# Holding back one weight transfer at the end of the first layer and moving half of another behind the last gathers

## The chip, the cores and the metric

The program runs on all 8 cores of one Trainium2 chip. Each core computes its own 48 of the 384 tokens, and the cores don't exchange data. The metric is the device time of the slowest core in microseconds; less is better.

## What is computed

The reference is one step of a two-layer backbone. Layer 0 mixes tokens with attention and pooling, layer 1 with a gated convolution; each layer then has a PEER channel mixer, which looks up 128 experts for each token. What matters here is this part:

```python
mp = jnp.split(jax.nn.silu(c_ctx) @ mod_w[l] + mod_b[l], 6, axis=-1)   # six modulation rows, ms alike from c
...
gb, gc, hh = jnp.split(h @ w_in, 3, axis=-1)        # convolution mixer of layer 1
...
s = jnp.einsum("nhpk,pek->nhpe", q, subkeys)        # q = h @ wq; top 16 of the sums give idx and gate g
act = jax.nn.gelu(jnp.einsum("nhed,nd->nhe", U[idx], xb), approximate=False)
return jnp.einsum("nhe,nhed->nd", g * act, V[idx])
...
xp = xp + mp[5] * peer(hp, ...)                     # the sixth modulation row gates PEER
y_prompt = rms_norm(xp, final_g)
```

## The kernel before

**Weights.** All large weights pass through SBUF once. The list `STREAM` gives their order; the blocks that this change touches are `hh` (a third of the convolution's input matrix), and `m1.5`, the modulation row that gates layer 1's PEER, last in the list. A modulation block, and each of `gc`, `hh`, `gb` and `c_out`, is a 1024x1024 matrix in two pieces of 2 MB, a 16 KB run in each of 128 partitions. SyncE issues the pieces in the order of the list. Ahead of each it waits until TensorE has used the piece that was in the same buffer (`ring_used`, line 362 and on). There are four ring buffers (`RINGB`), and at times three more in the gather buffers and one in `AREA_A`. All issues stand in one program order on SyncE, so a piece that waits holds back those behind it. The order from the end of layer 0 on is `gc`, `hh`, `gb`, `m1.4`, `c_out`, `m1.3`, four pieces `wq1.0` to `wq1.3`, and `m1.5`.

**Gathers.** PEER's work is a list of items, 50 in layer 0 (numbers 0 to 49) and 48 in layer 1 (50 to 97). For an item GpSimd issues one indirect DMA (line 418) that brings 128 rows of 8 KB, an expert's U and V side by side, into one of six buffers (`GBUF`). VectorE multiplies the U half with the token rows and sums (line 1200, "the item is dotted", semaphore `dots_made`). ScalarE makes gelu times gate and spreads it over a matrix (lines 911 to 913). TensorE multiplies that with the V half into the accumulator `ACC_BANK` (line 736, `v_used`). A gather waits until TensorE is done with the item six places before.

**Between the layers.** After item 49 the accumulator, times `m0.5`, goes onto `X`; then come the norm, `gc`, `hh`, `gb`, the convolution, `m1.4`, `c_out`, a norm with `m1.3`, and the queries from `wq1.0` (line 654), from which VectorE picks the first experts (line 1145). Only then can GpSimd issue the first gather of layer 1.

**m1.5.** Both pieces are fetched ahead of layer 1's gathers (the second goes into the buffer of `wq1.1`), multiplied beside items 14 and 18 of layer 1 (lines 433 for the bias, 457 for the weights), and copied into `M` by ScalarE beside item 22. After the last item VectorE runs

```python
dve.wait_ge(sem("v_used"), mine[-1] + 1)
taken(dve, f"m{l}.{GATE2}")
add_gated(ACC_BANK, GATE2).then_inc(sem("x_updated"), 1)
```

that is, the accumulator times `M` (line 980) and onto `X` (line 981). ScalarE's squares, a one-column matmul (line 515), the root on ScalarE, four short steps on VectorE, the scaling with the final gain (line 1216) and the store of the output follow.

Of the kernel before, what the change touches and what calls it, by code (L numbers as in the profile page):

```python
# [25 lines left out]
D = 1024  # L26
# [88 lines left out]

AREA = RING + SPARE
REFILL = PIECE0["hh"]
AREA_ITEM = ITEMS.index((0, PARTS - 1, 1, 3))
IN_AREA = PIECE0["m0.3"] + 1
OF_RING = PIECE0["gb"] + 1  # L120
# [33 lines left out]
for _name, _n in (("ident", P), ("row_kind", 2 * ROWS), ("pair", P), ("cos", 3 * HD), ("sin", 3 * HD), ("mask", 2),  # L154
# [20 lines left out]
CONV_AT = 44  # L175
BESIDE = [{("m1.0", 0): 6, ("m1.0", 1): 10, ("m1.1", 0): 15, ("m1.1", 1): 19, ("m0.5", 0): 24, ("m0.5", 1): 28,
           ("m1.2", 0): 47},
          {("m1.5", 0): 14, ("m1.5", 1): 18}]
TAKE_AT = [{14: "m1.0", 23: "m1.1", 32: "m0.5"}, {22: "m1.5"}]
ROW_TURN = {name: i for i, name in enumerate(("m0.1", "m0.4", "m1.1", "conv", "m1.4", "final"))}  # L180


# [18 lines left out]
def build_step(nc, x_all, x_own, weights, w_kv, w_pool, subkeys, cache_k, cache_v, par, small, qk_gain, table,  # L201
               peer_uv, y_own, k_own, v_own):
    ctx = ExitStack()
    with ctx:
# [5 lines left out]
        def sem(name):  # L210
            if name not in sems:
                sems[name] = ctx.enter_context(nc.semaphore(name))
            return sems[name]
# [95 lines left out]
        own_dve, own_act = sem("own_dve"), sem("own_act")  # L309
        ring_in = [sem(f"ring_in{i}") for i in range(AREA + 1)]  # L310
        gather_in = [sem(f"gather_in{i}") for i in range(GATHERS)]
        x_in = [sem(f"x_in{i}") for i in range(TILES)]
        bank_free = [sem(f"bank_free{i}") for i in range(2)]
        ring_used = sem("ring_used")

        def piece_buffer(n):
            b = BUFFER[n]
            if b < RING:
                return RINGB[:, b, :]
            if b == AREA:  # L320
                return AREA_A[:, :]
            at = spare_rows(b).start
            return GBUF[:, at:at + HELD, :].rearrange("p a b -> p (a b)")

        def half_rows(bank, half, cols=slice(None)):
            return PS[ROWS * half:ROWS * half + ROWS, bank, cols]
# [5 lines left out]
        def taken(eng, name):  # L332

            eng.wait_ge(bank_free[BLOCK_BANK[name]], BLOCK_USE[name] + 1)
# [20 lines left out]
        @block.sync  # L355
        def _(sp):
            for t in range(TILES):
                sp.dma_start(XA[:, t, :], x_all[t * P:t * P + P, :]).then_inc(x_in[t], 16)
            for n in range(PIECES):
                if n == PIECE0["kv"]:  # L360
                    sp.dma_start(TAB[:, TABLE_EARLY:], table[:, TABLE_EARLY:]).then_inc(sem("table_rest"), 16)
                if BEFORE[n] >= 0:
                    sp.wait_ge(ring_used, BEFORE[n] + 1)
                if n == IN_AREA:
                    sp.wait_ge(sem("probs_turned"), KB)
                if n >= REFILL and BUFFER[n] == AREA:
                    sp.wait_ge(sem("dots_made"), AREA_ITEM + 1)
                elif n >= REFILL and BUFFER[n] >= RING:
                    sp.wait_ge(sem("v_used"), last_item(BUFFER[n]) + 1)
                dst, src = piece_buffer(n), w_kv if n == PIECE0["kv"] else weights[n - (n > PIECE0["kv"]), :, :]  # L370
                sp.dma_start(dst[:, 0:src.shape[1]], src).then_inc(ring_in[BUFFER[n]], 16)
                if n == PIECE0["pool"]:

                    for dst, src in ((QKG[:, :, :], qk_gain), (KT[:, NALL:KEYS], cache_k), (VS[:, KB - 1, :], cache_v),
                                     (WPOOL[:, :, :], w_pool), (X[:, :], x_own), (SKT[:, :, :], subkeys)):
                        sp.dma_start(dst, src).then_inc(sem("operands_in"), 16)
            sp.wait_ge(sem("y_made"), 1)
            sp.dma_start(y_own, H[:, :]).then_inc(sem("out_done"), 16)
            sp.wait_ge(sem("out_done"), 16 * 3)
# [44 lines left out]
        def _(pe):  # L424
# [11 lines left out]
            def row_bank(name, v):  # L436

                if ROW_TURN[name]:
                    pe.wait_ge(sem("row_used"), ROW_TURN[name])
                spread(v, ROW_BANK).then_inc(sem("row_made"), 1)  # L440
# [22 lines left out]
            def modulation(name, between={}, pieces=(0, 1)):  # L463
                l, s = int(name[1]), int(name[3])
                if s in (SCALE1, SCALE2) and 0 in pieces:
                    row_bank(name, (V_N1 if s == SCALE1 else V_N2) + l)
                if name in QUARTERED:
                    quarter_block(name, V_MB + 6 * l + s, between=between)
                    spread_quarters(name)
                else:  # L470
                    wide_block(name, CONDX, bias=V_MB + 6 * l + s, between=between, pieces=pieces)

            def quarter_block(name, v, between={}, pieces=(0, 1)):

# [142 lines left out]
            for l in range(LAYERS):  # L617
# [97 lines left out]
                for i in mine:  # L715
# [23 lines left out]
                    for (name, piece), when in BESIDE[l].items():  # L739
                        if at == when:  # L740
                            modulation(name, pieces=(piece,))
            row_bank("final", V_FIN)
            pe.wait_ge(sem("indices_made"), PARTS * LAYERS)
            mean_square(3)

# [2 lines left out]
        def _(act):  # L748
# [89 lines left out]
            for l in range(LAYERS):  # L838
# [60 lines left out]
                for i in mine:  # L899
# [19 lines left out]
                    if at in TAKE_AT[l] and TAKE_AT[l][at][3] != str(SCALE1):  # L919
                        take_modulation(TAKE_AT[l][at])  # L920

            A.activation(NRM[:, 3, 9:10], NRM[:, 1, 9:10], ACT.Abs_reciprocal_sqrt)
            squares(3)

# [2 lines left out]
        def _(dve):  # L927
# [50 lines left out]
            def add_gated(bank, gate):  # L978

                own.do(V.tensor_tensor(TMP, PS[:, bank, :], M[:, gate, :], ALU.mult))  # L980
                return V.tensor_tensor(X[:, :], X[:, :], TMP, ALU.add)
# [177 lines left out]
            for l in range(LAYERS):  # L1159
                if l:  # L1160
                    norm(1, SHIFT1, SCALE1)
                    produced(dve, "hh")
                    taken(dve, "gc")
                    bank = BLOCK_BANK["hh"]
                    V.tensor_tensor(UC, PS[:, bank, :], GC, ALU.mult).then_inc(bank_free[bank], 1)

                    taken(dve, "hh")
                    dve.wait_ge(sem("row_used"), ROW_TURN["conv"] + 1)
                    dve.wait_ge(sem("u_moved"), 2)
                    own.mark(V.tensor_tensor(YC, PS[:, 3, :], CONVW[:, 0, :], ALU.mult))  # L1170
                    own.do(V.tensor_tensor(GC, UC, CONVW[:, 1, :], ALU.mult))
                    own.do(V.tensor_tensor(YC, YC, GC, ALU.add))
                    own.do(V.tensor_tensor(GC, PS[:, 4, :], CONVW[:, 2, :], ALU.mult))
                    own.do(V.tensor_tensor(YC, YC, GC, ALU.add))
                    taken(dve, "gb")
                    V.tensor_tensor(YC, YC, GB, ALU.mult).then_inc(sem("conv_made"), 1)
                    take_scale("m1.4")
                    produced(dve, "c_out")
                    bank = BLOCK_BANK["c_out"]
                    taken(dve, "m1.2")  # L1180
                    add_gated(bank, GATE1).then_inc(sem("x_updated"), 1)
                    dve.wait_ge(sem("x_updated"), 3)
                    V.sem_inc(bank_free[bank], 1)
                    norm(2, SHIFT2, SCALE2, late=True)
                else:
                    norm(0, SHIFT2, SCALE2, gain="m0.4", late=True)
                mine = MINE[l]
                for _ in picks(l, 0):
                    pass
                by_item(l, 0)  # L1190
                ahead = picks(l, 1)
                for _ in range(3):
                    next(ahead)
                for i in mine:
                    _, j, h, g = ITEMS[i]
                    at = i - mine[0]
                    dve.wait_ge(sem("xb_copied"), GROUPS * l + g + 1)
                    item_ready(dve, i)
                    rows = GBUF[:, i % GATHERS, 0:D]
                    V.tensor_tensor_reduce(out=rows, in0=rows, in1=XB[g][:, 0, :], scale=1.0, scalar=0.0, op0=ALU.mult,  # L1200
                                           op1=ALU.add, accum_out=DOT[:, i % GATHERS:i % GATHERS + 1]).then_inc(sem("dots_made"), 1)
                    for j in range(1, PARTS):
                        if at == PICKS_AT[j - 1][0]:
                            ahead = picks(l, j)
                        if at in PICKS_AT[j - 1]:
                            next(ahead, None)
                        if at == ITEMS_AT[j - 1]:
                            by_item(l, j)
                    if at in TAKE_AT[l] and TAKE_AT[l][at][3] == str(SCALE1):
                        take_scale(TAKE_AT[l][at])  # L1210
                dve.wait_ge(sem("v_used"), mine[-1] + 1)
                taken(dve, f"m{l}.{GATE2}")
                add_gated(ACC_BANK, GATE2).then_inc(sem("x_updated"), 1)
            variance(3)
            dve.wait_ge(sem("row_made"), ROW_TURN["final"] + 1)
            V.scalar_tensor_tensor(out=H[:, :], in0=X[:, :], scalar=NRM[:, 2, 0:1], in1=PS[:, ROW_BANK, :],
# [142 lines left out]
```

## Time and profile before

| | us |
|---|---|
| runs | 629.38, 630.24, 637.14 |
| median | 630.24 |
| profiled execution, span of its slowest core (5) | 628.6 |
| the same, slowest core's span and what lies around it | about 630.2 |
| DMA moved by that core | 200.43 MB, mean 319 GB/s |

The page's span runs from a core's first instruction to its last. The runs' time holds some 1.6 us more, by the difference of the median and this span. Busy shares of the slowest core are PE 69%, DVE 40%, ACT 26% and POOL 17%. The rows are times from the start of the span; a number in square brackets behind an instruction is the idle time before it and what ended that.

### The profile page before, as it was taken

What the parts mean: (1) busy time and instruction counts of PE and PEld (TensorE: products, weight loads), DVE (VectorE), ACT (ScalarE), POOL (GpSimd) and SP (SyncE); (2) the same over time, 40 slices, a digit from 0 to 9 for tenths busy, and PEclk for the clock granted to TensorE, in tenths of its full rate; (3) what the DMA queues carried; (4) which work ended last, traced back from release to release, by engine and by line L of the source; (5) the groups of instructions that cost most, each with busy time, mean ns of one, the idle gap of its engine ahead of it and who ended that gap; (6) DMA issues with size and microseconds to landing.
All of it is one profiled execution on the core that took longest, in us unless ns stands there. A gap on an engine that the chain in (4) does not pass through costs nothing.

```text
span 628.6 us, 5096 instructions; the slowest of 8 cores (618.8 to 628.6 us)
## 1 busy us (share of the span) xinstructions
PE 433.7 (69%) x1753; PEld 143.7 (23%) x1753; DVE 251.8 (40%) x750; ACT 163.2 (26%) x435; POOL 109.1 (17%) x116
## 2 busy tenths in 40 slices
PE   0979989786685566384466838998746848666664
PEld 0427443343131011021001103233321302110000
DVE  0320441254742445372343112212565556674334
ACT  4111241132431321230222113001414332422223
POOL 0012000003222223132133000000032332433210
PEclk9988768786686777577555679998976857956556
DMA  8999999999999999999999999999969899999992
GB/s 240 337 328 332 335 331 340 340 328 320 324 330 336 327 339 337 328 322 331 336 331 334 326 339 335 322 344 327 317 194 320 303 308 336 338 344 336 330 343 85
DMA packets 22668, 200.43 MB, mean 319 GB/s; under 512 B 2666, under 2 KB 3274, under 8 KB 4338
## 3 DMA queue, kind: packets, MB, share of 16 engines
q0 software_dynamic: 14112, 102.77, 49.9%
q1 hardware_dynamic: 8064, 97.06, 45.3%
q10 hardware_dynamic: 466, 0.27, 0.3%
q8 instruction: 14, 0.23, 0.1%
q14 instruction: 12, 0.10, 0.0%
HBM read 199.78 MB, written 0.31 MB: 318 GB/s over the span
## 4 chain that ended last, share of the span: by engine, by line
DMA 44%; PE 33%; issue 8%; DVE 7%; ACT 5%; POOL 1%; SPq 1%; DVEq 0%; POOLq 0%; ACTq 0%
DMA GBUF<-peer_uv,IDX 37%; PE PS L457 12%; PE PS L736 7%; DMA RINGB<-weights 5%; DVE GBUF L1200 3%; DMA GBUF<-peer_uv,NEAR_IDX 2%; PE PS L654 2%; PE PS L547 2%; PE PS L433 2%; PE PS L490 1%; PE PS L565 1%; POOL GBUF L418 1%; PE PS L684 1%; ACT AREA_D L913 1%; ACT GEL L912 1%
## 5 line engine op out<-in xcount | busy, mean ns | idle before, releaser
L736 PE MATMUL PS<-GBUF,AREA_D 128*64 128x512 f32 x392 | 158.8, 915 | 133.7 <-ACT AREA_D L913 128.7
L418 POOL DMA_INDIRECT GBUF<-peer_uv,IDX x96 | 100.3, 1045 | 435.1 <-PE PS L736 217.9
L1200 DVE CUSTOM_DVE_ANT_0 GBUF<-GBUF,AREA_A 128x1024 f32<-128x1024 f32 x64 | 78.0, 1224 | 86.2 <-DMA GBUF<-peer_uv,IDX 86.1
L736 PEld LDWEIGHTS PS<-GBUF,AREA_D 128*64 128x64 f32 x392 | 27.6, 182 | 248.5 <-ACT AREA_D L913 224.4
L911 ACT ACTIVATE GEL<-DOT 128x1 f32<-128x1 f32 x98 | 19.7, 201 | 236.7 <-DVE DOT L1200 236.3
L457 PE MATMUL PS<-RINGB,CONDX 128*64 128x512 f32 x192 | 53.9, 710 | 1.6 <-DMA RINGB<-weights 1.6
L1200 DVE CUSTOM_DVE_ANT_0 GBUF<-GBUF,AREA_B 128x1024 f32<-128x1024 f32 x16 | 19.6, 1225 | 52.6 <-DMA GBUF<-peer_uv,IDX 52.6
L913 ACT ACTIVATE AREA_D<-TAB,GEL 128x64 f32<-128x64 f32 x98 | 34.1, 348 | 3.2
L1200 DVE CUSTOM_DVE_ANT_0 GBUF<-GBUF,AREA_C 128x1024 f32<-128x1024 f32 x16 | 19.6, 1226 | 35.7 <-DMA GBUF<-peer_uv,IDX 35.7
L912 ACT ACTIVATE GEL<-GEL,GATE 128x1 f32<-128x1 f32 x96 | 28.3, 294 | 3.1
L457 PEld LDWEIGHTS PS<-RINGB,CONDX 128*64 128x64 f32 x192 | 15.9, 167 | 42.7 <-issue 40.1
L433 PE MATMUL PS<-PAR,TAB 40*64 40x512 f32 x68 | 23.3, 797 | 0.0
L457 PE MATMUL PS<-RINGB,HT 128*64 128x512 f32 x96 | 22.2, 612 | 1.4 <-ACT HT L778 1.4
L654 PE MATMUL PS<-GBUF,HT 128*64 128x256 f32 x128 | 21.4, 508 | 1.4 <-ACT HT L778 1.4
L684 PE MATMUL PS<-H,EXPAND 64*128 64x512 f32 x52 | 18.6, 800 | 5.3 <-ACT AREA_A L877 5.3
L457 PE MATMUL PS<-GBUF,CONDX 128*64 128x512 f32 x80 | 19.4, 635 | 0.0
L654 PE MATMUL PS<-RINGB,HT 128*64 128x256 f32 x128 | 17.0, 425 | 0.0
L527 PE MATMUL PS<-TAB,AREA_A 128*128 128x128 f32 x24 | 4.4, 366 | 17.2 <-DVE AREA_A L988 17.2
L862 ACT ACTIVATE AREA_C<-PS 128x256 f32<-128x256 f32 x8 | 3.1, 383 | 50.5 <-PE PS L654 28.9
L1141 DVE TENSOR_TENSOR AREA_D<-PS,TAB 128x448 f32<-128x448 f32 (+1 forms) x8 | 4.7, 590 | 28.1 <-PE PS L693 28.1
L654 PEld LDWEIGHTS PS<-GBUF,HT 128*64 128x64 f32 x128 | 11.8, 182 | 10.1 <-issue 5.0
L954 DVE COPY ROW<-PS 128x512 f32<-128x512 f32 x4 | 2.8, 688 | 28.1 <-PE PS L457 28.1
(199 smaller groups left out, 433.2 us busy)
## 6 DMA issues: line engine op xcount, KB each, us to landing
RINGB<-weights SPq DMA_DIRECT2D x27, 2048.0 KB, 25.7
GBUF<-weights SPq DMA_DIRECT2D x14, 2048.0 KB, 23.9
AREA_A<-weights SPq DMA_DIRECT2D x3, 2048.0 KB, 17.5
AREA_A<-x_all SPq DMA_DIRECT2D x3, 512.0 KB, 8.3
GBUF<-peer_uv,IDX POOLq DMA_INDIRECT x96, 14.6
RINGB<-w_kv SPq DMA_DIRECT2D x1, 1024.0 KB, 36.4
TAB<-table SPq DMA_DIRECT2D x1, 895.5 KB, 33.6
WPOOL<-w_pool SPq DMA_DIRECT2D x1, 256.0 KB, 34.2
```

What stands on the lines that cost most here:

```text
L418: pool.indirect_dma_start(out=GBUF[:, i % GATHERS, :], out_offset=None, in_=peer_uv, in_offset=bass.IndirectOffsetOnAxis(ap=rows, axis=0))\
L433: ins = T.matmul(half_rows(bank, half), pick, PAR[:, :], start=True, stop=stop, tile_position=(0, ROWS * half))
L457: ins = T.matmul(half_rows(bank, half), lhs[:, k, :], piece_buffer(n)[:, at:at + HALF], start=bias is None and k == 0, stop=k == KC - 1, t ...
L490: ins = T.matmul(PS[QROWS * q:QROWS * (q + 1), bank, 0:QW], CONDX[:, k, PICK:ROWS], piece_buffer(n)[:, at:at + QW], start=False, stop=k == ...
L547: ins = T.matmul(PS[:, 4 + t, 0:256], HF[:, k, t * P:t * P + P], piece_buffer(n)[:, at:at + 256], start=k == 0, stop=k == KC - 1)
L654: ins = T.matmul(half_rows(BLOCK_BANK[name], half, slice(0, 2 * P)), HT[:, k, :], piece_buffer(n)[:, at:at + 2 * P], start=k == 0, stop=k ...
L684: ins = T.matmul(PS[:, 3 + half, :], EXPAND[T0:T0 + ROWS, g * P:g * P + P], H[T0:T0 + ROWS, :], start=True, stop=True, tile_position=(T0, 0))
L736: ins = T.matmul(half_rows(ACC_BANK, half), WM[:, i % GATHERS, :], GBUF[:, i % GATHERS, c0:c0 + HALF], start=at == 0, stop=i == mine[-1], ...
L911: own.do(A.activation(GEL[:, s:s + 1], DOT[:, s:s + 1], ACT.Gelu))
L912: own.do(A.activation(GEL[:, s:s + 1], GEL[:, s:s + 1], ACT.Copy, scale=gate))
L913: A.activation(WM[:, s, :], band, ACT.Copy, scale=GEL[:, s:s + 1]).then_inc(sem("weights_made"), 1)
L1200: V.tensor_tensor_reduce(out=rows, in0=rows, in1=XB[g][:, 0, :], scale=1.0, scalar=0.0, op0=ALU.mult, op1=ALU.add, accum_out=DOT[:, i % GA ...
```

## The change

The first piece of `hh` waits in addition until `dots_made` says that items up to 47 are dotted (before: up to 45, for the buffer's sake). `m1.5`'s second piece is no longer fetched behind `wq1.3`: SyncE waits until item 94 (the fourth from last) is dotted and then issues it in four parts of 512 KB, 4 KB in each partition, each with a semaphore of its own. TensorE no longer multiplies it beside item 18, but after the last item and the row of the final gain, part by part. The result is not copied into `M`. After the last item ScalarE copies the accumulator into `TMP`, and VectorE multiplies `TMP` with `m1.5`'s PSUM bank and adds that to `X`. Layer 0 keeps its own end.

```diff
+HELD_BACK = LAST0 - 2
+TAIL = PIECES - 1
+TAIL_ITEM = len(ITEMS) - 4
...
-          {("m1.5", 0): 14, ("m1.5", 1): 18}]
-TAKE_AT = [{14: "m1.0", 23: "m1.1", 32: "m0.5"}, {22: "m1.5"}]
+          {("m1.5", 0): 14}]
+TAKE_AT = [{14: "m1.0", 23: "m1.1", 32: "m0.5"}, {}]
...
+                if n == REFILL:
+                    sp.wait_ge(sem("dots_made"), HELD_BACK + 1)
...
+                if n == TAIL:
+                    sp.wait_ge(sem("dots_made"), TAIL_ITEM + 1)
+                    for kk in range(KH):
+                        rows = slice(kk * D, (kk + 1) * D)
+                        sp.dma_start(dst[:, rows], src[:, rows]).then_inc(tail_in[kk], 16)
+                    continue
...
+            def last_piece(name):
+                bank = BLOCK_BANK[name]
+                for kk in range(KH):
+                    pe.wait_ge(tail_in[kk], 16)
+                    for half in range(2):
+                        at = kk * D + half * HALF
+                        ins = T.matmul(half_rows(bank, half), CONDX[:, KH + kk, :], piece_buffer(TAIL)[:, at:at + HALF],
+                                       start=False, stop=kk == KH - 1, tile_position=(0, ROWS * half))
+                ins.then_inc(ring_used, 1)
...
             row_bank("final", V_FIN)
+            last_piece("m1.5")
             pe.wait_ge(sem("indices_made"), PARTS * LAYERS)
             mean_square(3)
...
+            act.wait_ge(sem("v_used"), len(ITEMS))
+            A.activation(TMP, PS[:, ACC_BANK, :], ACT.Copy).then_inc(sem("acc_copied"), 1)
             A.activation(NRM[:, 3, 9:10], NRM[:, 1, 9:10], ACT.Abs_reciprocal_sqrt)
             squares(3)
...
+                if l:
+                    dve.wait_ge(sem("acc_copied"), 1)
+                    produced(dve, "m1.5")
+                    own.do(V.tensor_tensor(TMP, PS[:, BLOCK_BANK["m1.5"], :], TMP, ALU.mult))
+                    V.tensor_tensor(X[:, :], X[:, :], TMP, ALU.add).then_inc(sem("x_updated"), 1)
+                else:
...
```

## Rows read from the trace of the kernel before

**Rows 1.** The page: the span, and the DMA rate in 40 slices of 15.7 us
```profile
span 628.6 us, 5096 instructions; the slowest of 8 cores (618.8 to 628.6 us)
...
GB/s 240 337 328 332 335 331 340 340 328 320 324 330 336 327 339 337 328 322 331 336 331 334 326 339 335 322 344 327 317 194 320 303 308 336 338 344 336 330 343 85
```

**Rows 2.** The view of the cores: span and mean granted clock
```profile
core 1: 627.2 us, clock 0.772
...
core 5: 628.6 us, clock 0.733
```

**Rows 3.** Busy time by stretch: PE, PEld, DVE, ACT, POOL, granted clock, DMA share, GB/s
```profile
456.00:460.00 4.00, 3.10 (x16) 1.76 (x18) 2.35 (x12) 0.85 (x1) 0.83 (x1) 0.67 0.11 45
460.00:464.00 4.00, 2.74 (x22) 1.45 (x18) 3.56 (x25) 0.00 (x0) 2.92 (x5) 0.90 0.46 141
...
616.00:620.00 4.00, 3.02 (x10) 0.42 (x8) 1.66 (x4) 1.85 (x7) 0.00 (x0) 0.50 0.01 6
```

**Rows 4.** The timeline at the end of layer 0: start, duration, engine, line
```profile
346.48 0.33 SPq L371 DMA_DIRECT2D AREA_A<-weights  x1
...
353.19 1.23 DVE L1200 CUSTOM_DVE_ANT_0 GBUF<-GBUF,AREA_C 128x1024 f32<-128x1024 f32 x1 [3.59 <-DMA GBUF<-peer_uv,IDX]
...
357.33 1.97 PE L433 MATMUL PS<-PAR,TAB 40*64 40x512 f32 x4
...
359.23 4.91 PE L457 MATMUL PS<-RINGB,CONDX 128*64 128x512 f32 x16
...
362.76 1.23 DVE L1200 CUSTOM_DVE_ANT_0 GBUF<-GBUF,AREA_B 128x1024 f32<-128x1024 f32 x1 [8.34 <-DMA GBUF<-peer_uv,IDX]
...
372.57 1.23 DVE L1200 CUSTOM_DVE_ANT_0 GBUF<-GBUF,AREA_B 128x1024 f32<-128x1024 f32 x1 [8.58 <-DMA GBUF<-peer_uv,IDX]
...
376.82 0.69 DVE L980 TENSOR_TENSOR AREA_D<-PS,M 128x512 f32<-128x512 f32 x1 [3.02 <-PE PS L736]
```

**Rows 5.** DMA queues, 346.48 to 372.4: packets, MB, share (q0 gathers, q1 weights)
```profile
q1 hardware_dynamic: 410, 6.06, 66.5%
q0 software_dynamic: 381, 2.70, 34.5%
```

**Rows 6.** The weights' queue in 349.4 to 350.4
```profile
q1 hardware_dynamic: 1, 0.02, 7.3%
```

**Rows 7.** DMA issues at 398.05 (m1.3, second) and 404.4 (wq1.0): us to landing
```profile
GBUF<-weights SPq DMA_DIRECT2D x1, 2048.0 KB, 24.6
...
GBUF<-weights SPq DMA_DIRECT2D x1, 2048.0 KB, 25.0
```

**Rows 8.** The timeline: the users of these two pieces, and layer 1's first gather
```profile
429.93 3.60 PE L457 MATMUL PS<-GBUF,CONDX 128*64 128x512 f32 x16
...
436.37 5.36 PE L654 MATMUL PS<-GBUF,HT 128*64 128x256 f32 x32 [0.69 <-ACT HT L778]
...
459.17 0.94 POOL L418 DMA_INDIRECT GBUF<-peer_uv,IDX  x1 [114.49 <-DVE IDX L1145]
```

**Rows 9.** The timeline at the end: items 94 and 97, and what follows
```profile
608.44 1.22 DVE L1200 CUSTOM_DVE_ANT_0 GBUF<-GBUF,AREA_C 128x1024 f32<-128x1024 f32 x1 [1.49 <-DMA GBUF<-peer_uv,IDX]
...
617.64 1.22 DVE L1200 CUSTOM_DVE_ANT_0 GBUF<-GBUF,AREA_B 128x1024 f32<-128x1024 f32 x1 [1.22 <-DMA GBUF<-peer_uv,IDX]
...
619.87 1.73 PE L736 MATMUL PS<-GBUF,AREA_D 128*64 128x512 f32 x4 [0.48 <-ACT AREA_D L913]
...
621.53 1.07 PE L433 MATMUL PS<-PAR,TAB 40*64 40x512 f32 x4
621.65 0.69 DVE L980 TENSOR_TENSOR AREA_D<-PS,M 128x512 f32<-128x512 f32 x1 [2.77 <-PE PS L736]
```

**Rows 10.** The gathers' queue in 610 to 617
```profile
q0 software_dynamic: 327, 2.29, 78.7%
```

**Rows 11.** The timeline beside item 14 of layer 1: m1.5's first piece
```profile
519.06 1.97 PE L433 MATMUL PS<-PAR,TAB 40*64 40x512 f32 x4
520.96 5.96 PE L457 MATMUL PS<-RINGB,CONDX 128*64 128x512 f32 x16
```

More of the change, by code:

```diff
@@ L311, in build_step @@
         gather_in = [sem(f"gather_in{i}") for i in range(GATHERS)]
+        tail_in = [sem(f"tail_in{i}") for i in range(KH)]
         x_in = [sem(f"x_in{i}") for i in range(TILES)]
@@ L1210, in _ @@
                         take_scale(TAKE_AT[l][at])
-                dve.wait_ge(sem("v_used"), mine[-1] + 1)
-                taken(dve, f"m{l}.{GATE2}")
-                add_gated(ACC_BANK, GATE2).then_inc(sem("x_updated"), 1)
+                if l:
[4 more added lines that the diff above has]
+                else:
+                    dve.wait_ge(sem("v_used"), mine[-1] + 1)
+                    taken(dve, f"m{l}.{GATE2}")
+                    add_gated(ACC_BANK, GATE2).then_inc(sem("x_updated"), 1)
             variance(3)
```

## The prediction

> **What bounds the kernel now.** I read the page's rates by slice first. The core moves 320 to 344 GB/s in nearly every slice [rows 1], so over most of the span the kernel is bound by its transfers, and removing work from an engine brings nothing there. The bytes stay the same in this change. So the places to look at are those where the transfers pause, and where the order of the bytes makes somebody wait. The slices show two pauses besides the start: 194 GB/s in the 30th and 85 in the last [rows 1]. The table by stretch places them: the DMA share falls to 0.11 in 456 to 460 and 0.46 in 460 to 464, and it is 0.01 in 616 to 620 [rows 3]. The first pause is the hand-over between the layers: all weights are in, and the first gather is issued only at 459.17, when VectorE has its indices [rows 8]. The second is the end of the work behind the last gather: its dot starts at 617.64 and the span ends at 628.6, 11.0 us later [rows 1, 9].
>
> The timeline then shows what the order of bytes does at the end of layer 0. The first piece of hh is issued at 346.48. The dots of items 47, 48 and 49 start at 353.19, 362.76 and 372.57, each having waited for its gather [rows 4]. From 346.48 to 372.4 the gathers' queue moved 2.70 MB and the weights' queue 6.06 MB [rows 5], 8.76 MB in 25.9 us or 338 GB/s. Alone at that rate the gathers would have been through in 2.70/0.338 = 8.0 us, near 354.5. The weights take two thirds of the engines' time and the last gather comes some 15 us late.
>
> **Part 1: hh held back.** Item 47 would come without competition. Its share of 2.70 MB lands near 351 (its dot was at 353.19, and the first weight bytes show only in 349.4 to 350.4 [rows 4, 6]), so it is dotted near 352.4 and hh is issued then, 6 us later than now. The first weight bytes came 3.3 us after the issue or a little more, with 1 packet in 349.4 to 350.4 [rows 4, 6]; so they come near 356.0. By then the gathers are all but through, and item 49 lands near 357.5. TensorE is now the later one: item 47 ends at about 355.2, the bias row and the first piece of m1.2 stand behind it with 364.14 - 357.33 = 6.8 us [rows 4], so to 362.0, then items 48 and 49 at some 1.1 us each at full clock. The accumulator is ready near 364.3 instead of 376.82 [rows 4]: 12.5 us earlier. Behind the waiting hh on SyncE stand hh's second piece, gb and all the rest of the list. hh's second is now issued at 352.13 at the earliest and moves by about 1 us; gb waits for TensorE anyway.
>
> How much of these 12.5 us reaches the first gather of layer 1? The chain between the layers needs weights, which come at the rate of the transfers, and no bytes are saved before it. From each piece's issue and time to landing I took its slack against its first use. It shrinks along the list, and is least at two pieces: the second of m1.3 lands at 398.05 + 24.6 = 422.65 and is used at 429.93, a slack of 7.3; wq1.0 lands at 404.4 + 25.0 = 429.4 and is used at 436.37, a slack of 7.0 [rows 7, 8]. If the weights kept their times, the chain could move up by 7.0 and would then wait for them. They lose a little: the gathers are through near 354.5 and the first weight byte comes near 356.0, so 1.5 us of transfer are lost. Its bounds are 0, if slow engines still have gather packets then, and 3.3, the whole delay from issue to first byte. That leaves 7.0 - 1.5 = **5.5 us** (3.7 to 7.0). TensorE, which never waits long for weights now, would wait for them at m1.3 or wq1.0.
>
> **Part 2: the hand-over.** By moving m1.5's second piece away, 2.1 MB or 6.2 us at 338 GB/s, the weights' stream ends near 451 to 452 instead of 456 to 458. With the first gather issued at 459.17 - 5.5 = 453.7, nothing is left for it to share with. Had the piece stayed, the gathers would have met its last 2 to 4 us. So this removal pays for itself only by keeping the 5.5 us whole; in the kernel before it lay in the pause, free of charge [rows 3]. The gather phase itself (158.5 us from the first issue to the last dot [rows 8, 9]) is a matter of 50 MB at the transfers' rate, and I take it as unchanged; the 16 matmuls and the copy that leave it lie beside transfers and give nothing (0 to 1 us, since the DMA queue can run short where TensorE is late).
>
> **Part 3: the end.** Times here are those of before, to be shifted by the 5.5. Item 94 is dotted at 609.7 [rows 9]; four issues follow, and the first weight bytes come 3.3 to 3.6 us later, near 613.3. In 610 to 617 the gathers still had 2.29 MB to move [rows 10]; at 338 GB/s 1.15 MB of it are left at 613.3, 3.4 us of work. The parts have 4 KB in a partition, against 8 KB rows of the gathers and 16 KB of whole pieces. With whole pieces the packets of the two queues were about equal in number, 410 against 381, and the bytes went by packet size [rows 5]. Going by numbers, 4 KB parts get a third and the gathers two thirds: 3.4 us become 5.1, **2 us** more with what the latest engine adds. The bounds are 0 (gathers ahead in the rings) and 6.2 (the whole piece ahead of them).
>
> The Trainium skill ("DMA: Bandwidth & Descriptors", section "Queues, rings and completion order") says that each DMA engine takes turns between its queues packet by packet. By that rule the smaller parts lose, as I have taken it; by the split of the bytes in rows 5 alone the gathers would be three times slower and the term 6.2. The same page's section "Bandwidth" asks for transfers of at least 1 MiB for three quarters of the peak; 512 KB parts would then come later than I reckon, which the next paragraph's margin absorbs.
>
> Behind item 97 TensorE runs, in its own order, the bias row of the final gain (4 instructions) and then the 16 of the last piece, and the gate on VectorE now waits for all of these, where it waited only for item 97. Before, this row ran beside the gate [rows 9]. The cost depends on the clock. At 2.4 GHz it is 1.07 + 3.60 = 4.7 us [rows 8, 9]. The same 20 instructions, begun right behind an item at 1.2 GHz, took 6.8 us beside item 47 and 7.9 beside item 14 of layer 1 [rows 4, 11]; the clock rose midway. Before, the last three items came within 9.2 us and the clock was up by 621.5 [rows 9]; with gathers stretched they come further apart, TensorE is less busy, and a low clock is likelier. I take **6.5 us**. The last part of the piece lands near 613.3 + (1.15 + 2.1)/0.338 = 622.9 plus 2, and is wanted at 623.7 + 2 + 4 = 629.5: 4.5 us of cover. ScalarE's copy of the accumulator (0.6) and its table load lie beside the matmuls, and VectorE's product and sum are as before. The end grows by 2 + 6.5 = **8.5 us** (4.7 to 14).
>
> **The sum.** -5.5 + 8.5 = +3.0. The profiled execution is 628.6 plus 1.6 around it, 630.2, the median of the runs. Forecast: **633.2**, no change by the 2% (12.6 us) that a measurement of this kernel can tell.
>
> **Rivals.**
> *Weights don't bind (faster).* If the weights' stream loses nothing and comes a little sooner, say because no gather shares the engines after 357, the slack is 10, the first gather is issued at 449, and the stream is through at 451. Then the first part brings about 9, and with the clock already up at the end (4.7 + 1.5) the sum is -3: 627. For it: core 1, with a span of 627.2 [rows 2], may have more slack, and the metric is the slowest core. Against: rows 7 and 8, in the core that ends last. Chance 0.2.
> *The last gathers starve (slower).* The place is the last three gathers, and the mechanism the one of rows 4, weights ahead of gathers. If the tail piece gets its two thirds in spite of its 4 KB, gather 97 lands 6 us late and TensorE works at 1.2 GHz for longer (7.9): 6.2 + 7.9 - 5.5 = +8.6, 639. It outweighs the gain from a delay of some 3 us on, given the 6.5. For it: two thirds is what the queue took before. Against: the packet numbers of rows 5. Chance 0.15.
> *The hold does nothing.* If the gathers' lateness is not the weights' doing, or the hold's pause eats the slack (4 us or more before the first weight byte), the first part is worth 0 to 1.5 and only the end is left: 637 to 639. Against: items are dotted 9.6 and 9.8 us apart right after hh's first bytes [rows 4, 6], while the last three of layer 1, with no weights beside them, need 9.2 us together [rows 9]. Chance 0.1.
> *My own case*, 630 to 636.5: 0.5. The remaining 0.05 is for an end of both gains and losses beyond these.
>
> **How the numbers follow.** The range takes in the rivals on both sides, since neither alone may be left out for 0.8: 625 to 640. Over 2% slower (above 642.8) needs the starving, no gain at the front and a slow clock together: 0.03. Over 2% faster (below 617.6) would need the end to cost nothing and all 12.5 us of part 1: 0.01.
>
> **What the profile after would show.** Right: dots of items 48 and 49 some 3 us apart and line 980 of layer 0 near 364; TensorE (457 or 654) waiting for a weight DMA near 420 to 425; layer 1's first gather near 453.7; the DMA pause between the layers shorter; items 95 to 97 about 4 us apart; 20 matmul instructions between item 97 and the gate, 6 to 7 us, with no wait for a part. Wrong: first gather near 449 (weights didn't bind) or 458 (the hold bought nothing); item 97 landing at the old distance behind item 94, 9.2 us, or over 14; TensorE waiting for the fourth part at the end, which would say that the 4.5 us of cover is not there.

## The result, and the profile after

| | before | changed |
|---|---|---|
| median of 20 runs, us | 634.25 (626.28 to 641.08) | 632.71 (628.93 to 636.11) |
| span of the slowest core in the profiled execution | 628.6 | 630.7 |

The ratio is 1.0053, 95% interval 1.003 to 1.0077: 0.5% slower, below the 2% bound, where +0.5% (633.2 against 630.2) was forecast. The ratio leaves out disturbed executions, of which before had more; that is why its median stands above the changed kernel's.

The page of the changed kernel, first the span and the rates by slice. They answer to [rows 1].

```profile
span 630.7 us, 5100 instructions; the slowest of 8 cores (621.3 to 630.7 us)
...
GB/s 243 347 323 324 331 339 338 342 328 329 337 337 335 339 324 328 341 347 308 337 328 327 323 338 326 339 326 338 232 304 332 322 335 336 331 336 333 338 276 17
```

The pause between the layers has moved one slice forward and is shallower: 232 is its lowest slice, where before had 194. The last two slices hold 276 and 17 instead of 343 and 85: the transfers end in the 39th and the engines' work behind them is longer.

The end of layer 0, from the timeline of core 4, the slowest, answers to [rows 4].

```profile
349.96 1.22 DVE L1227 CUSTOM_DVE_ANT_0 GBUF<-GBUF,AREA_C 128x1024 f32<-128x1024 f32 x1 [1.71 <-DMA GBUF<-peer_uv,IDX]
...
351.27 0.33 SPq L384 DMA_DIRECT2D AREA_A<-weights  x1
...
353.45 1.23 DVE L1227 CUSTOM_DVE_ANT_0 GBUF<-GBUF,AREA_B 128x1024 f32<-128x1024 f32 x1 [2.27 <-DMA GBUF<-peer_uv,IDX]
...
354.56 3.65 PE L470 MATMUL PS<-RINGB,CONDX 128*64 128x512 f32 x16
...
358.95 1.23 DVE L1227 CUSTOM_DVE_ANT_0 GBUF<-GBUF,AREA_B 128x1024 f32<-128x1024 f32 x1 [4.26 <-DMA GBUF<-peer_uv,IDX]
...
362.31 0.69 DVE L1007 TENSOR_TENSOR AREA_D<-PS,M 128x512 f32<-128x512 f32 x1 [2.12 <-PE PS L760]
```

Items 47, 48 and 49 are dotted 3.5 and 5.5 us apart where they were 9.6 and 9.8, hh is issued as item 47's dot ends, and layer 0's gate starts at 362.31 instead of 376.82. The DMA queues say how soon hh's bytes came, in 352.2 to 353.2 (packets, MB, share; q1 holds the weights).

```profile
q0 software_dynamic: 33, 0.22, 66.5%
q1 hardware_dynamic: 4, 0.07, 39.4%
```

The first packets come 0.9 to 1.9 us behind the issue at 351.27, and not 3.3 as read from [rows 4, 6]. The gathers still take 66.5% of the engines' time there, but when hh is issued only 0.76 MB of them are left, where before had 2.70 MB [rows 5]. Read in steps of 0.4 us, the delay is 0.8 to 3.2 us over the eight cores, where the cores of before have 3.2 to 4.0. Between the layers TensorE now waits for weights. From the waits of 362 to 451 (in total, times, longest), and the second line from the timeline:

```profile
PE PS L470 <- DMA GBUF<-weights: 2.9, 1, 2.9
...
420.78 5.35 PE L470 MATMUL PS<-GBUF,CONDX 128*64 128x512 f32 x16 [2.85 <-DMA GBUF<-weights]
```

This is m1.3's second piece, the one whose slack was read from [rows 7, 8]. Before, no matmul between layer 0's gate and the first gather waited for weights in any core; now they do in all eight. The busy time by stretch (columns as in [rows 3]) shows what is left of the pause before the first gather:

```profile
448.00:450.00 2.00, 2.00 (x12) 1.10 (x13) 1.47 (x5) 0.00 (x0) 0.00 (x0) 0.60 0.29 119
450.00:452.00 2.00, 2.00 (x12) 1.17 (x10) 1.90 (x12) 0.00 (x0) 1.61 (x2) 0.54 0.16 45
452.00:454.00 2.00, 1.70 (x16) 0.86 (x12) 1.86 (x15) 0.25 (x1) 1.39 (x3) 1.00 0.84 221
```

The end, from the timeline, answers to [rows 9].

```profile
599.03 1.23 DVE L1227 CUSTOM_DVE_ANT_0 GBUF<-GBUF,AREA_C 128x1024 f32<-128x1024 f32 x1 [1.55 <-DMA GBUF<-peer_uv,IDX]
...
600.34 2.27 SPq L382 DMA_DIRECT2D RINGB<-weights  x4
...
611.09 1.22 DVE L1227 CUSTOM_DVE_ANT_0 GBUF<-GBUF,AREA_B 128x1024 f32<-128x1024 f32 x1 [3.54 <-DMA GBUF<-peer_uv,IDX]
...
613.33 1.98 PE L760 MATMUL PS<-GBUF,AREA_D 128*64 128x512 f32 x4 [2.80 <-ACT AREA_D L938]
615.23 1.97 PE L446 MATMUL PS<-PAR,TAB 40*64 40x512 f32 x4
...
617.13 6.30 PE L493 MATMUL PS<-RINGB,CONDX 128*64 128x512 f32 x16
...
623.55 0.69 DVE L1242 TENSOR_TENSOR AREA_D<-PS,AREA_D 128x512 f32<-128x512 f32 x1 [11.23 <-PE PS L493]
```

Items 94 and 97 are 12.06 us apart instead of 9.20. The gate starts 12.46 us behind the last dot instead of 4.01, and in between TensorE runs the row and the 16 instructions without a wait.

One core is one sample, and the slowest one is another core in each execution. So the same starts were read in the timelines of all eight cores and averaged. These means carry the comparisons below. "To item 94" is from the first gather to item 94's dot, "end" from item 97's dot to the final scaling.

| us, mean of 8 cores | layer 0's gate | first gather | to item 94 | 94 to 97 | end | final scaling at |
|---|---|---|---|---|---|---|
| before | 374.5 | 456.9 | 146.4 | 8.8 | 7.7 | 619.8 |
| changed | 361.4 | 448.7 | 147.5 | 11.1 | 15.7 | 623.0 |
| difference (of the unrounded means) | -13.1 | -8.1 | +1.0 | +2.4 | +8.0 | +3.2 |

### The profile page after: what moved, and what is told of

It reads as the page before. It is cut to its first block, busy times and chain, and to the rows that moved or that the text cites. A ratio compares the mean times of both kernels' runs of the same rounds, so it can differ in the third digit from the quotient of the medians.

```text
span 630.7 us, 5100 instructions; the slowest of 8 cores (621.3 to 630.7 us)
## 1 busy us (share of the span) xinstructions
PE 423.6 (67%) x1753; PEld 139.5 (22%) x1753; DVE 252.1 (40%) x750; ACT 163.4 (26%) x435; POOL 110.3 (17%) x116
## 4 chain that ended last, share of the span: by engine, by line
DMA 54%; PE 23%; DVE 9%; issue 7%; ACT 6%; SPq 1%; POOL 1%; DVEq 0%; POOLq 0%; ACTq 0%
DMA GBUF<-peer_uv,IDX 33%; DMA GBUF<-peer_uv,NEAR_IDX 7%; PE PS L470 6%; PE PS L760 6%; DMA GBUF<-weights 6%; DMA RINGB<-weights 5%; DMA AREA_A<-weights 4%; DVE GBUF L1227 4%; PE PS L678 2%; PE PS L571 2%; PE PS L446 1%; PE PS L493 1%; ACT AREA_D L938 1%; ACT GEL L937 1%; PE PS L708 1%
## 5 line engine op out<-in xcount | busy, mean ns | idle before, releaser
L470 PE MATMUL PS<-RINGB,CONDX 128*64 128x512 f32 x176 | 47.0, 681 | 1.7 <-DMA RINGB<-weights 1.7
L470 PEld LDWEIGHTS PS<-RINGB,CONDX 128*64 128x64 f32 x176 | 13.9, 160 | 37.4 <-issue 34.8
L678 PE MATMUL PS<-GBUF,HT 128*64 128x256 f32 x128 | 19.0, 463 | 1.4 <-ACT HT L803 1.4
```

Source lines behind the costliest of these rows:

```text
L470: ins = T.matmul(half_rows(bank, half), lhs[:, k, :], piece_buffer(n)[:, at:at + HALF], start=bias is None and k == 0, stop=k == KC - 1, t ...
L678: ins = T.matmul(half_rows(BLOCK_BANK[name], half, slice(0, 2 * P)), HT[:, k, :], piece_buffer(n)[:, at:at + 2 * P], start=k == 0, stop=k ...
```

## The experiments

The theory (A) is that of the prediction: the hold moves the hand-over up until the weights' arrival bounds it, and the end pays for the moved piece twice, in gathers slowed by it and in TensorE's work. Kernels sent together ran on one chip. The kernel before was profiled only beside the first result, and positions shift between chips: the same changed kernel has layer 0's gate at 361.4, 361.1 and 356.2. So positions are best compared within one table, and with before the distances between two starts. In the tables all times are means of 8 cores of one profiled execution, as above; ratios are to before, with intervals.

### The two parts alone, less weight, and the changed kernel again

**The hold alone.**

```diff
 (kernel before)
+                if n == REFILL:
+                    sp.wait_ge(sem("dots_made"), HELD_BACK + 1)      # HELD_BACK = LAST0 - 2
```

> The kernel before with the hold of hh alone; m1.5 is fetched, multiplied and copied as before. Theory A (the terms add, the hand-over is bound by the weights' arrival): layer 1's first gather is issued about 8 us earlier, near 449 as in the changed kernel, but m1.5's second piece is then still in transfer for 2 to 3 us of the gathers' start. The end stays as before (gate some 3.8 us behind the last dot). Sum -8 + 2.5 = -5.5 us: 0.991 of before. Rival B (the two parts need each other): the second piece fills the pause and takes from the gathers all that the hold gives, 1.000.

**The tail alone.**

```diff
 (changed kernel)
-                if n == REFILL:
-                    sp.wait_ge(sem("dots_made"), HELD_BACK + 1)
```

> The changed kernel without the hold of hh. Theory A: fetching m1.5's second piece last brings nothing at the front, because it lay in the pause before the first gather, which is set by VectorE's indices; the end grows by about 10.4 us (2.4 on the last gathers, 8.0 on TensorE): 1.016 of before, first gather at the time of before. Rival B: the free pause lets the first gathers land sooner and half of the cost at the end comes back, 1.008.

**Less weight between the layers.**

```diff
 (changed kernel)
-                sp.dma_start(dst[:, 0:src.shape[1]], src).then_inc(ring_in[BUFFER[n]], 16)
+                wide = HALF // 2 if n == PIECE0["gb"] + 1 else src.shape[1]
+                sp.dma_start(dst[:, 0:wide], src[:, 0:wide]).then_inc(ring_in[BUFFER[n]], 16)
```

> The changed kernel with gb's second piece fetched only in its first 256 of 4096 columns (TensorE multiplies whatever the buffer holds there, so that part of the convolution's gate is not computed). This takes 2 MB, about 5.8 us, out of the weights' stream between the layers and leaves all instructions. Theory A (weights' arrival bounds the hand-over): TensorE's waits for weights between the layers, about 5 us in all, go away, layer 1's first gather is issued 4 to 5 us earlier than in the changed kernel, time 0.998 of before. Rival C (the chain of engines bounds it): first gather within 1 us of the changed kernel's, 1.005.

**The changed kernel again**, unedited.

> The changed kernel as it is, on the chip of the other three, as their base: 1.005 of before; first gather near 449, TensorE's wait for weights between the layers about 5 us in all, last three gathers 2.4 us longer, gate 11.8 us behind the start of the last dot against 3.8.

| | ratio | layer 0's gate | first gather | waits for weights | to item 94 | 94 to 97 | end | final scaling at |
|---|---|---|---|---|---|---|---|---|
| hold alone | 0.9824 (0.9787 to 0.9862) | 360.2 | 447.7 | 3.1 | 149.9 | 8.9 | 8.1 | 614.5 |
| tail alone | 1.0158 (1.0118 to 1.0198) | 374.6 | 460.3 | 0.0 | 146.1 | 11.1 | 15.9 | 633.5 |
| short gb | 0.9924 (0.9893 to 0.9955) | 359.6 | 445.0 | 0.2 | 146.7 | 11.3 | 15.8 | 618.9 |
| changed again | 0.9964 (0.9937 to 0.999) | 361.1 | 449.6 | 2.3 | 146.4 | 11.4 | 16.0 | 623.3 |

The columns separate cleanly. The hold alone sets layer 0's gate (360.2 and 361.1 with it, 374.6 without) and the first gather; the tail alone sets the last two stretches (+2.3 and +8.2). Without the hold and with the piece moved away, nothing comes back at the front: rival B of the tail run is out. The pause before the first gather is then simply empty, as the busy time by stretch of its slowest core shows (columns as in [rows 3]); that core's first gather is issued at 466.26.

```profile
461.00:463.00 2.00, 1.13 (x4) 0.30 (x4) 0.00 (x0) 0.77 (x2) 0.00 (x0) 1.00 0.02 4
463.00:465.00 2.00, 1.42 (x6) 0.80 (x8) 0.36 (x1) 0.52 (x1) 0.00 (x0) 0.59 0.00 0
465.00:467.00 2.00, 2.00 (x14) 1.17 (x12) 1.90 (x10) 0.00 (x0) 0.74 (x1) 0.55 0.00 0
```

With the hold alone m1.5's second piece fills that pause, and the DMA share (the figure before the last) never drops:

```profile
444.00:448.00 4.00, 2.26 (x8) 0.60 (x8) 1.71 (x7) 1.81 (x4) 0.00 (x0) 1.00 0.96 324
448.00:450.00 2.00, 1.43 (x8) 0.83 (x10) 0.75 (x2) 0.52 (x1) 0.00 (x0) 0.76 1.06 340
450.00:452.00 2.00, 2.00 (x12) 1.19 (x10) 1.93 (x13) 0.00 (x0) 0.94 (x1) 0.50 0.86 287
```

What this costs the gathers is the column "to item 94": 149.9 against 146.4 in the changed kernel on the same chip, 3.5 us (the prediction had 2 to 4, the expectation 2.5). The figure is loose: this column differs by 2 us between executions of the changed kernel, and the hold alone has 147.2 in its second execution, 0.8 above before. So moving the piece buys 1 to 3.5 us in the gathers and pays 2.4 + 8 at the end. The hold alone beats both kernels, with a ratio of 0.9824; against the changed kernel beside it that is 1.4% or 8.8 us, and the last column gives the same 8.8. Theory A had 0.991 of before: right in direction and place, and too small by nearly 1%.

Short gb tells what bounds the hand-over. The 2 MB less changed no instruction of the engines. The waits for weights fell from 2.3 to 0.2 and the first gather came 4.6 us sooner (4 to 5 expected). The ratio fell by 0.4% against 0.7% expected. But 1.5 of the 4.6 us are there already at layer 0's gate (359.6 against 361.1), where gb's second piece is not yet in play, so only 3.1 are the missing bytes' doing. They divide by core. The six cores of the changed kernel that waited for weights (0 to 3, 6, 7) go from 88.6 to 84.6 us between the gate and the first gather; cores 4 and 5, which waited for none, from 88.4 to 87.8. Theory A holds in the six, and rival C, that the chain of engines bounds it, in the two. Core 5 is the slowest of that execution: its TensorE ran m1.2's 16 instructions at 1.2 GHz, in 6.19 us, and its gate came at 367.11.

The changed kernel itself measured 0.9964 here, and 1.0053 at first. Each lies outside the other's interval, so the sign differs between the two sets. The means say where the difference lies. The tail run has before's front, and its first gather comes 85.7 us behind layer 0's gate, against 82.3 in before's profile, with no wait for weights in either. In two stretches of 10 us each, from 10 to 32 us behind the gate, its cores show a mean granted clock of 0.81 to 0.99, where before's show 0.95 to 1.00. A slower chain is hidden behind the weights once the hold is in, and not before; the last experiment below shows such a case core by core. Between these two runs of one chip the hold is worth 460.3 - 449.6 = 10.7 us, against 8.1 between the first two profiles. These 2.6 us are about half of the 5.6 between the two ratios; the rest is open, and the clock was not varied by itself.

### The end taken apart

The base is the changed kernel once more.

> The changed kernel again, as the base of the three others on this chip. Between 0.996 and 1.005 of before, as the two earlier measurements on two chips were; last three gathers 11.1 to 11.4 us from dot to dot, final scaling 15.7 to 16.0 us behind the start of the last dot.

**The tail piece in one transfer.**

```diff
 (changed kernel)
-                    for kk in range(KH):
-                        rows = slice(kk * D, (kk + 1) * D)
-                        sp.dma_start(dst[:, rows], src[:, rows]).then_inc(tail_in[kk], 16)
+                    sp.dma_start(dst[:, 0:PIECE], src).then_inc(tail_in[0], 16)
...
+                pe.wait_ge(tail_in[0], 16)
                 for kk in range(KH):
-                    pe.wait_ge(tail_in[kk], 16)
...
```

> The changed kernel with m1.5's second piece fetched as one transfer, 16 KB in each partition, in place of four parts of 4 KB. Theory D (the queues take turns by packets, so bytes go by packet size): the last gathers get one third instead of two thirds of the engines; items 94 to 97 take 3 to 4 us longer than in the changed kernel, about 14.5 to 15 us in all, and the whole moves by as much, +3.5 us. Rival E (the share doesn't depend on the packet's size): within 1 us of the changed kernel, 11.1 to 11.4 us.

**The final row made early.**

```diff
 (changed kernel)
-            row_bank("final", V_FIN)
+                    if l and at == 32:
+                        row_bank("final", V_FIN)
             last_piece("m1.5")
```

> The changed kernel with the bias row of the final gain made on TensorE beside item 32 of layer 1 instead of behind the last item. Theory A (the end is bound by TensorE's order and not by the arrival of the parts): the final scaling comes 1.5 to 2 us sooner behind the last dot, 13.9 to 14.3 us. Rival F (the last part's arrival decides): no change, 15.7 to 16.0, and TensorE waits for a weight transfer there.

**Half of the last product.**

```diff
 (changed kernel, in last_piece)
                     pe.wait_ge(tail_in[kk], 16)
+                    if 0 < kk < KH - 1:
+                        continue
```

> The changed kernel with only the first and the fourth part of m1.5's second piece multiplied (the two in between are fetched and left out of the product). 8 of the 16 matmul instructions are gone. Theory A (TensorE bound, clock mostly at 1.2 GHz there): 3.0 to 3.5 us less between the last dot and the final scaling, about 12.5 us. Rival F (arrival of the fourth part): less than 1 us, and a wait for a weight transfer ahead of the last matmuls. If the part lands near 4.5 us ahead of its use, as the prediction reckoned, no such wait shows.

| | ratio | first gather | to item 94 | 94 to 97 | end | final scaling at |
|---|---|---|---|---|---|---|
| base | 1.002 (0.9986 to 1.0054) | 444.0 | 145.6 | 10.9 | 16.0 | 616.5 |
| one transfer | 1.0063 (0.9997 to 1.0129) | 443.1 | 145.6 | 15.7 | 15.9 | 620.4 |
| row early | 1.0024 (0.9967 to 1.008) | 445.1 | 144.9 | 11.9 | 12.8 | 614.6 |
| half product | 1.0044 (0.9984 to 1.0105) | 443.6 | 145.4 | 11.4 | 13.6 | 614.0 |

The ratios are too wide to rank these; the stretches aren't. With one transfer the last three gathers take 4.8 us longer than the base, and nothing else moves. Two rows of each timeline show it for the slowest core, the dots of items 96 and 97, first one transfer and then the base:

```profile
600.42 1.23 DVE L1225 CUSTOM_DVE_ANT_0 GBUF<-GBUF,AREA_B 128x1024 f32<-128x1024 f32 x1 [2.85 <-DMA GBUF<-peer_uv,IDX]
608.34 1.23 DVE L1225 CUSTOM_DVE_ANT_0 GBUF<-GBUF,AREA_B 128x1024 f32<-128x1024 f32 x1 [6.68 <-DMA GBUF<-peer_uv,IDX]
```

```profile
599.60 1.23 DVE L1227 CUSTOM_DVE_ANT_0 GBUF<-GBUF,AREA_B 128x1024 f32<-128x1024 f32 x1 [1.58 <-DMA GBUF<-peer_uv,IDX]
603.98 1.23 DVE L1227 CUSTOM_DVE_ANT_0 GBUF<-GBUF,AREA_B 128x1024 f32<-128x1024 f32 x1 [3.15 <-DMA GBUF<-peer_uv,IDX]
```

Item 97's dot comes 7.9 us behind item 96's where the gather meets 16 KB packets, and 4.4 where it meets 4 KB ones. The number of transfers was changed along with the packets. What the two queues moved while both were busy decides between these: one transfer (core 6, 599 to 603), then the base (core 7, 598.5 to 600.5).

```profile
q1 hardware_dynamic: 56, 0.92, 63.7%
q0 software_dynamic: 53, 0.43, 41.7%
```

```profile
q0 software_dynamic: 63, 0.48, 69.6%
q1 hardware_dynamic: 50, 0.20, 30.4%
```

The numbers of packets are nearly equal in both, and the bytes follow the packets' size: the gathers keep a third beside 16 KB packets and two thirds beside 4 KB ones. So the size of the packets sets what a competing queue loses (theory D, rival E is out). By the rule of the Trainium skill ("DMA: Bandwidth & Descriptors", section "Queues, rings and completion order"), that each DMA engine goes round its queues by packets, this is what should come out, and the trace agrees: +4.8 us for fourfold packets. The same page's section "Bandwidth" asks for at least 1 MiB in a DMA for three quarters of the peak; a loss by the 512 KB parts, issued back to back, didn't show. In 602 to 612 of the changed kernel (core 4; packets, MB, share) the 4 KB packets moved 1.99 MB in 54.0% of the engines' time and the gathers 1.34 MB in 38.7%, 3.7 against 3.5 MB for the whole of it:

```profile
q1 hardware_dynamic: 542, 1.99, 54.0%
q0 software_dynamic: 194, 1.34, 38.7%
```

The early row saved 3.2 us of the end where 1.5 to 2 were expected, and the half product 2.4 where 3.0 to 3.5 were. The reason is TensorE's clock, visible in its timelines. Early row, slowest core:

```profile
609.24 1.98 PE L760 MATMUL PS<-GBUF,AREA_D 128*64 128x512 f32 x4 [2.40 <-ACT AREA_D L939]
611.00 4.94 PE L493 MATMUL PS<-RINGB,CONDX 128*64 128x512 f32 x16
```

Half product, slowest core:

```profile
607.80 1.97 PE L446 MATMUL PS<-PAR,TAB 40*64 40x512 f32 x4
609.70 3.68 PE L495 MATMUL PS<-RINGB,CONDX 128*64 128x512 f32 x8
```

Eight instructions take 3.68 us at 1.2 GHz, and did so in seven of the eight cores. In most cores the clock rises to 2.4 GHz only in the second half of the sixteen (in core 4 of the first changed execution the granted clock is 0.50 up to 622 and 1.00 from 623, and they began at 617.13). So what is cut away is mostly the fast half: 5.95 - 3.68 = 2.3 us in a typical core. With the row gone, the sixteen took 4.1 to 5.6 us (mean 4.9) and not the base's 5.2 to 6.2 (mean 5.9): that is 1.0 of the 3.2 us, and the row itself 1.9. Why they met the rise so early isn't shown. In no run did the last matmuls wait for a part (rival F is out).

### How long to hold

The base is the hold alone again; the two others change one constant of it.

> The kernel before with the hold at item 47, m1.5 as before; the base of the two others and a second measurement of the version that was the fastest so far: 0.982 to 0.990 of before (the two parts' difference between chips so far was 0.9 per cent).

```diff
-HELD_BACK = LAST0 - 2
+HELD_BACK = LAST0 - 3
```

> The same with the hold ended one item earlier, when item 46 is dotted (before the change: 45). Theory A (the hand-over is bound by the weights' arrival, so layer 0's end has some 4 us to spare): layer 0's end comes 2 to 4 us later, because weights share with the last gather, and layer 1's first gather stays within 1 us; time within 0.3 per cent of the hold at 47. Rival C (the chain of engines decides): first gather and time 2 to 4 us later, +0.5 per cent.

```diff
-HELD_BACK = LAST0 - 2
+HELD_BACK = LAST0
```

> The same with the hold ended only when item 49, the last of layer 0, is dotted. Theory A: layer 0's end is as with the hold at 47 (near 360), but the weights' stream starts 5 to 6 us later and the transfers pause for that; TensorE's waits for weights between the layers grow by about as much, layer 1's first gather comes 5 to 6 us later, time +0.8 to +0.9 per cent. Rival C (the chain decides and weights have slack): the same time as with the hold at 47.

| | ratio | layer 0's gate | first gather | waits for weights | to item 94 | final scaling at |
|---|---|---|---|---|---|---|
| until item 47 | 0.9876 (0.9841 to 0.9911) | 356.3 | 443.6 | 2.3 | 147.2 | 607.9 |
| until item 46 | 0.9953 (0.9911 to 0.9995) | 362.3 | 446.0 | 0.0 | 145.0 | 608.2 |
| until item 49 | 0.9941 (0.9911 to 0.9972) | 356.2 | 447.6 | 2.6 | 147.5 | 612.4 |

One item less costs 6.0 us at layer 0's gate, of which 2.4 reach the first gather; the waits for weights are gone. So neither theory is whole: 3.6 us are absorbed, as A says, and the rest arrives, as C says. At the hold until 46 the chain is the later of the two again. The hold until 49 keeps the gate and moves the first gather by 4.0 (5 to 6 expected): the weights start late, and the DMA engines stand still for it, as the stretches of its slowest core show.

```profile
350.00:352.00 2.00, 2.00 (x10) 0.50 (x10) 1.20 (x2) 0.70 (x3) 0.00 (x0) 0.81 0.33 139
352.00:354.00 2.00, 2.00 (x10) 0.58 (x8) 1.23 (x2) 0.37 (x3) 0.00 (x0) 0.81 0.00 0
354.00:356.00 2.00, 2.00 (x10) 0.65 (x8) 0.00 (x0) 0.62 (x2) 0.00 (x0) 0.81 0.10 25
```

The means hide two kinds of core. For the first 40 us behind the gate six cores of this run (0 to 3, 6, 7) had a granted clock near 0.81, as this one, and needed 4.38 us for 16 instructions that take 3.60 at 2.4 GHz; in the hold until 47 two cores did (4, 5). Cores at such a clock need 91.1 us from the gate to the first gather here and 90.6 with the hold until 47: the slow chain hides the late weights. Cores at a clock near 1.00 need 92.2 (cores 4, 5, with waits for weights of 6.6 and 8.3 us) and 86.2 (waits 3.0 in the mean). There the late start costs 6.0 us, as theory A has it, and its rival holds in the others. Item 47 is the best of the three holds, and the hold alone is the fastest version, measured twice: 0.9824 and 0.9876. For the hold until 46 the profiled execution gives 0.3 us and the runs 0.8%; that gap stays open.

## Why the prediction was right, and where its terms were off

- **The sum** was +3.0, the measured ratio gives +3.3, and the mean of the cores +3.2. It was closer than its terms deserve: the front was 2.6 us too small, and the misses at the end and in the gather phase add to 2.9 the other way. It was also luck in the chip: the two other measurements of the changed kernel, 0.9964 and 1.002, are -2.3 and +1.3 us.
- **End of layer 0:** 12.5 us sooner predicted, 13.1 measured. The tail run, where this stays at 374.6, shows that the hold does it. The inner step was wrong: in core 4 item 49 landed last, and not TensorE behind m1.2. TensorE's row and 16 instructions took 1.08 and 3.65 us at 2.4 GHz, where I had carried over 6.8, and item 49 was dotted 7.7 us behind hh's issue, where I had it land after 5.1. The two misses nearly cancel. Where the clock stayed at 1.2 GHz (core 3, 1.97 and 6.16 us) TensorE was last as predicted, and the gate came at 366.42.
- **First gather:** 5.5 predicted, 8.1 measured. The mechanism, slack against the weights' arrival, was right for most cores: the waits at m1.3 appeared, and short gb removed them. The sign given for being wrong, a first gather near 449, nearly came (450.08 in core 4) although TensorE waited 2.85 us for weights; the time alone couldn't tell the two apart. The 1.5 us deducted for a transfer pause was the step that failed. I took the 3.3 us from issue to first byte out of a stretch with 2.70 MB of gathers still to come; with 0.76 MB left, weights came within 1 to 2 us. The 7.0 was also read in one core. The least slack of each core of before, read in the same way, runs from 4.7 to 10.7, and its mean is 8.1, what was measured.
- **m1.5's second piece at the front:** free in the pause before, 2 to 4 us of sharing had it stayed. The hold alone shows 3.5 and, in its second execution, 0.8 against before.
- **Gather phase:** taken as unchanged, measured +1.0. In the changed kernel's second and third execution it is 146.4 and 145.6, so this is scatter.
- **Last gathers:** 2 predicted, 2.4 measured (2.1 to 3.1 in the other runs with four parts, against 8.8). Turns by packets, one third against two, were shown by the packet numbers of the one-transfer run and its base.
- **TensorE at the end:** 6.5 predicted, 8.0 to 8.3 measured. The term was mis-sized. The work began at 1.2 GHz in all eight cores (the row took 1.97 us in each), so in place of an average over 4.7, 6.8 and 7.9 [rows 4, 8, 9, 11] the last should have been taken. The cover for the fourth part was larger than the 4.5 us reckoned (where 623.7 + 2 + 4 is 629.7 and not 629.5): in core 4 the weights are through near 614 and the last four instructions begin near 622.3.
- **Rivals:** "the hold does nothing" is out by the hold alone. Starving came true only when the packets were made four times as large. "Weights don't bind" was wrong in its reason in the cores that waited, though its size for the front (9) was nearer than mine.

## What to carry to other kernels

When transfers are the bound, look at who waits for the order of the bytes: holding a prefetch back for the last critical gathers cost one wait and gave 1.2 to 1.8%, up to the point where the held stream itself is late. Read per core whether the chain waits for the held stream: the same hold until item 49 cost 6.0 us at full clock and 0.5 where the clock was 0.81. Don't move a transfer out of a pause in which it is free into an end where its arithmetic becomes serial. Where a small urgent transfer meets a bulk one on another queue, the bulk one's packet size decides what the urgent one keeps.

## What the runs showed of the hardware

- The delay from a weight transfer's issue to its first byte isn't a constant: 3.2 to 4.0 us over the cores of before, with 2.4 to 3.1 MB of gathers still to come, and 0.8 to 3.2 us over those of the changed kernel, with 0.3 to 1.1 MB.
- Two queues share by packets, one for one while both are busy (56 against 53, and 50 against 63): the last gather's dot came 7.9 us behind the one before beside 16 KB packets and 4.4 beside 4 KB ones. The 4 KB packets were no slower per byte than the gathers' 8 KB ones.
- Sixteen matmul instructions behind a sparse stretch took 4.1 to 6.5 us, 3.60 at 2.4 GHz throughout, and 4.38 at a granted clock of 0.81. The first eight of them alone took 3.68 at 1.2 GHz.
